# Norm 2 and the tails of the attention transposed by DMA, two weights loaded in pieces, in a decoder block on 8 cores

### Which function is being tuned?

```python
h = rmsnorm(x, norm1_g) * (1.0 + sc1) + sh1                  # norm 1
q, k, v, glu, gates = split(h @ w_in)
a = diff_attention(q, k, v, lam, rel_bias)                    # 4 heads, two softmaxes each, causal
a = rmsnorm(a, attn_sub_g) * (1.0 - lam_init)                 # over the 128 values of a head
a = a.reshape(b, s, 512) @ w_o_attn
u = causal_depthwise_conv(u_lin * sigmoid(u_gate), conv_w, conv_b)
cv = silu(layernorm(u)) @ w_o_conv + b_o_conv
y = sigmoid(g_attn) * a + sigmoid(g_conv) * cv
x = x + gt1 * (y @ w_out)
h2 = rmsnorm(x, norm2_g) * (1.0 + sc2) + sh2                  # norm 2
fg, fu = split(h2 @ w_ffn_in)                                 # 2 x 2816 columns
x = x + gt2 * ((silu(fg) * fu) @ w_ffn_out)
return rmsnorm(x, final_g)
```

### What was edited?

The transposes of norm 2 and of the chunks' tails go from TensorE to SyncE's queue, as DMAs with transpose=True from SBUF to SBUF; the PSUM banks, TensorE instructions and the tail's VectorE copy go away. Norm 2's scaling of a tile goes from GpSimd to ScalarE, and its scale and shift are applied in place on H2T in SBUF, one tile later than before. The load of w_out is cut into four pieces and that of w_ffn_out into four pieces per load, each piece between other loads of GpSimd's queue. In norm 1 the first four sums of squares come ahead of the first eviction, and the third tile of x is loaded ahead of two loads of w_ada. The load of w_o_attn moves to a fixed step.

```diff
 # TensorE
-                if g in TAIL:
-                    attn_tail(TAIL[g])
...
-                q.wait_ge(dv_an, dv_an.at(NH * 8 - 1))
+                for i in range(3):
+                    q.wait_ge(d_an[i], d_an[i].at(NH * 8 - 1 - (NH * 8 - 1 - i) % 3))
...
-                if 3 <= t <= 10:
-                    norm2_tr(0, t - 3)
...
-                        unit += 1
-                        if unit % 2 == 1 and nbg:
-                            t_ = nbg.pop(0)
-                            if t_ >= 2:
-                                norm2_tr(1, t_ - 2)
 # ScalarE
-            square1(0)
-            square1(1)
+            for t in range(4):
+                square1(t)
...
+            def norm2_xs(k):
+                q.wait_ge(po_rs, po_rs.at(2, k))
+                if k >= 2:
+                    q.wait_ge(d_tr[k % 2], d_tr[k % 2].at(k - 2))
+                e.activation(out=XSF[k % 2], in_=X1[k], func=AF.Identity,
+                             scale=rsB[:, k:k + 1]).then_inc(ac_xs.sem, ac_xs.up(k))
...
-                q.wait_ge(pe_tr, pe_tr.at(2, k))
+                q.wait_ge(d_tr[0], d_tr[0].at(k - 1))
+                q.wait_ge(d_tr[1], d_tr[1].at(k))
...
                 for kc in range(4):
-                    I = e.activation(out=H2T[:, kc, c0:c0 + 256], in_=pb[:, kc, :], func=AF.Identity,
+                    hp = H2T[:, kc, c0:c0 + 256]
+                    I = e.activation(out=hp, in_=hp, func=AF.Identity,
                                      bias=S2t[:, kc:kc + 1], scale=A2[:, kc:kc + 1])
...
-                if 3 <= t <= 10:
-                    norm2_ev(0, t - 3)
+                if 1 <= t <= 8:
+                    norm2_xs(t - 1)
+                if 4 <= t <= 11:
+                    norm2_ev(0, t - 4)
 # VectorE: an_ev (the tail's copy) is gone, norm2_ev works in place on H2T in the same way
-                if 3 <= t <= 10:
-                    norm2_ev(0, t - 3)
+                if 4 <= t <= 11:
+                    norm2_ev(0, t - 4)
 # GpSimd
-                q.wait_ge(po_rs, po_rs.at(2, k))
-                if k >= 2:
-                    q.wait_ge(pe_tr, pe_tr.at(2, k - 2))
-                e.tensor_scalar(out=XSF[k % 2], in0=X1[k], scalar1=rsB[:, k:k + 1], scalar2=None,
-                                op0=ALU.mult).then_inc(po_xs.sem, po_xs.up(2, k))
...
-            e.dma_start(out=WOUT, in_=wout3).then_inc(d_wout.sem, d_wout.up(by=16))
             for k in range(12, 16):
                 load_wg(k)
+                i = 2 * (k - 12)
+                e.dma_start(out=WOUT[:, i:i + 2, :], in_=wout3[:, i:i + 2, :]).then_inc(d_wout.sem, d_wout.up(by=16))
...
-            def load_wo(k):
+            def load_wo(k, parts=range(4)):
...
+                    f0, f1 = i * NF // 4, (i + 1) * NF // 4
+                    e.dma_start(out=WO[s_][:, f0:f1, :], in_=wfo3[:, f0:f1, nq * 256:(nq + 1) * 256]).then_inc(
+                        d_wo[s_].sem, d_wo[s_].up(*((k,) if i == 3 else (k, i)), by=16))
...
-                    if g in (3, 7):
-                        load_wo(hf * 4 + g // 4)
+                    if 1 <= g <= 8:
+                        load_wo(hf * 4 + (g - 1) // 4, [(g - 1) % 4])
 # SyncE
+                if g - 7 in CHUNK_END:
+                    k = CHUNK_END[g - 7]
+                    h, c = k // 8, k % 8
+                    q.wait_ge(ac_ant, ac_ant.at(k))
+                    e.dma_start(out=ANv[:, h, c * 256:(c + 1) * 256].rearrange("p (s n) -> p s n", n=128),
+                                in_=ant[k % 3], transpose=True).then_inc(d_an[k % 3].sem, d_an[k % 3].up(k, by=16))
...
             for t in range(8, NT):
                 load_x1(t)
-            for i in range(40, 48):
+            load_wb(40)
+
+            def norm2_tr(k):
+
+                q.wait_ge(ac_xs, ac_xs.at(k))
+                if k < 8:
+                    q.wait_ge(pe_gate, pe_gate.at('c', 7, 3))
+                else:
+                    q.wait_ge(pe_ff1, pe_ff1.at(0, NF - 1, 1, 1))
+                c0 = k % 8 * 128
+                e.dma_start(out=H2T[:, :, c0:c0 + 128], in_=XSF[k % 2], transpose=True).then_inc(
+                    d_tr[k % 2].sem, d_tr[k % 2].up(k, by=16))
+
+            for k in range(8):
+                norm2_tr(k)
+            for i in range(41, 48):
                 load_wb(i)
...
+            for k in range(8, 16):
+                norm2_tr(k)
```

More of the change, by code:

```diff
@@ L149 @@
 FILL, DONE = fill_table()
-TAIL = {g + 11: k for g, k in CHUNK_END.items()}
-NSLOT = NS + 16
+NSLOT = NS + 8
 ADA2 = {36 * (i // 2) + 18 + 12 * (i % 2): 16 + i for i in range(8)}
@@ L213, in program @@
         d_out = [sig("d_out%d" % i) for i in range(2)]
+        d_tr = [sig("d_tr%d" % i) for i in range(2)]
+        d_an = [sig("d_an%d" % i) for i in range(3)]
         po_set, po_rs, po_step = sig("po_set"), sig("po_rs"), sig("po_step")
-        po_xs, po_wb, po_pw, po_cs = sig("po_xs"), sig("po_wb"), sig("po_pw"), sig("po_cs")
+        po_wb, po_pw, po_cs = sig("po_wb"), sig("po_pw"), sig("po_cs")
         pe_gt, pe_tr, pe_v = sig("pe_gt"), sig("pe_tr"), sig("pe_v")
         pe_q, pe_glu, pe_s, pe_av = sig("pe_q"), sig("pe_glu"), sig("pe_s"), sig("pe_av")
-        pe_conv, pe_an, pe_ln = sig("pe_conv"), sig("pe_an"), sig("pe_ln")
+        pe_conv, pe_ln = sig("pe_conv"), sig("pe_ln")
         pe_gate, pe_wout, pe_ff1, pe_ff2 = sig("pe_gate"), sig("pe_wout"), sig("pe_ff1"), sig("pe_ff2")
@@ L224, in program @@
         ac_lam, ac_eb, ac_glu, ac_p, ac_o = sig("ac_lam"), sig("ac_eb"), sig("ac_glu"), sig("ac_p"), sig("ac_o")
-        ac_sq, ac_ant = sig("ac_sq"), sig("ac_ant")
+        ac_sq, ac_ant, ac_xs = sig("ac_sq"), sig("ac_ant"), sig("ac_xs")
         ac_ln, ac_var, ac_gate, ac_ff = sig("ac_ln"), sig("ac_var"), sig("ac_gate"), sig("ac_ff")
@@ L230, in program @@
                                                           sig("dv_v"), sig("dv_ht"), sig("dv_xs"))
-        dv_q, dv_u, dv_p, dv_d, dv_an = sig("dv_q"), sig("dv_u"), sig("dv_p"), sig("dv_d"), sig("dv_an")
+        dv_q, dv_u, dv_p, dv_d = sig("dv_q"), sig("dv_u"), sig("dv_p"), sig("dv_d")
         dv_conv, dv_ln, dv_u2, dv_y = sig("dv_conv"), sig("dv_ln"), sig("dv_u2"), sig("dv_y")
@@ L336, in program @@
         oS = [V(o_TMP + i * 2080, F32, 4, 129) for i in range(3)]
-        ant = [V(o_TMP + 6240 + i * 512, BF16, 2, 128) for i in range(3)]
+        ant = [V(o_TMP + 6272 + i * 512, BF16, 256) for i in range(3)]
         gluT = [V(o_TMP + 8 * KB + i * 2048, F32, 512) for i in range(2)]
@@ L484, in unit_part @@
                         I.then_inc(pe_conv.sem, pe_conv.up(4 * st + gl))
[L486 to L493, removed]
             def scores(g):
@@ L549, in _ @@
                     values_sum(g - SK)
-            late_tails = [TAIL[g] for g in range(NS + SK, NSLOT) if g in TAIL]
             banks.first, banks.of = 0, 8
@@ L576, in _ @@
                 gate_a(it)
-            for k in late_tails:
-                attn_tail(k)
             q.wait_ge(dv_set, dv_set.at('WOA'))
@@ L625, in _ @@
                 I.then_inc(pe_gate.sem, pe_gate.up('c', f, m))
[L627 to L638, removed]
             q.wait_ge(d_wout, d_wout.at())
@@ L678, in _ @@
                             gt_item(GT_F[f])
-                nbg = list(range(10)) if hf == 0 else []
                 q.wait_ge(dv_act, dv_act.at(hf, NF - 1, 1, 1))
-                unit = 0
                 for nq in range(4):
@@ L719, in norm1_ev @@
                 I.then_inc(ac_ht.sem, ac_ht.up(1, pr))
-            square1(0)
-            square1(1)
+            for t in range(4):
+                square1(t)
             for pr in range(8):
                 norm1_ev(pr)
-                for t in (range(2, 5) if pr == 0 else range(2 * pr + 3, min(2 * pr + 5, NT))):
-                    square1(t)
+                if pr < 6:
+                    square1(2 * pr + 4)
+                    square1(2 * pr + 5)
             q.wait_ge(d_bias, d_bias.at())
@@ L770, in _ @@
                     if k >= 3:
-                        q.wait_ge(pe_an, pe_an.at(k - 3))
+                        q.wait_ge(d_an[k % 3], d_an[k % 3].at(k - 3))
                     for s_ in range(2):
-                        I = e.activation(out=ant[k % 3][:, s_, :], in_=oS[k % 3][:, s_, 0:128], func=AF.Identity,
+                        I = e.activation(out=ant[k % 3][:, s_ * 128:(s_ + 1) * 128], in_=oS[k % 3][:, s_, 0:128], func=AF.Identity,
                                          scale=epi[k % 3][5][:, s_:s_ + 1])
@@ L857, in _ @@
                         k += 1
-                nbg = list(range(10)) if hf == 0 else []
+                nbg = list(range(11)) if hf == 0 else []
                 unit = 0
@@ L872, in _ @@
                                 norm2_sq(1, t_)
-                            if t_ >= 2:
-                                norm2_ev(1, t_ - 2)
+                            if 1 <= t_ <= 8:
+                                norm2_xs(8 + t_ - 1)
+                            if t_ >= 3:
```

(37 more changed lines are left out.)

### What did one profiled run look like?

One profiled execution on the slowest core, in us unless ns is written; L12 is line 12 of the kernel. 1 busy time (PEld: TensorE's weight loads), 2 busy tenths in 40 slices (PEclk: granted clock), 3 DMA queues, 4 the chain that ended last, 5 costly groups with the idle time before them and its releaser, 6 DMA issues.

```text
span 1142.0 us, 19449 instructions; the slowest of 8 cores (1119.0 to 1142.0 us)
## 1 busy us (share of the span) xinstructions
PE 1013.1 (89%) x6644; PEld 553.3 (48%) x6644; DVE 598.8 (52%) x1076; ACT 437.1 (38%) x867; POOL 312.5 (27%) x417
## 2 busy tenths in 40 slices
PE   0379998998998699998998999898999999999996
PEld 0244554454544344443444444343689644444885
DVE  5464547557354348755787744343434743333335
ACT  1362767767786335633433111111253211111121
POOL 0241526426246620011029011110184212110013
PEclk9999999999999899998999999899999999999998
DMA  8994140500142242599563069698067559592345
GB/s 284 288 187 38 24 71 2 73 22 2 38 48 29 56 56 38 67 195 256 128 185 37 1 90 139 100 139 115 1 77 101 148 74 125 75 125 37 42 62 148
DMA packets 124864, 106.22 MB, mean 93 GB/s; under 512 B 36960, under 2 KB 109920, under 8 KB 124768
## 3 DMA queue, kind: packets, MB, share of 16 engines
q0 software_dynamic: 104832, 48.24, 36.7%
q1 hardware_dynamic: 19936, 56.75, 16.3%
HBM read 140.62 MB, written 8.39 MB: 130 GB/s over the span
## 4 chain that ended last, share of the span: by engine, by line
PE 67%; DMA 11%; DVE 7%; issue 5%; POOL 4%; ACT 3%; SPq 2%; DVEq 0%; ACTq 0%; POOLq 0%
PE ps L689 12%; PE ps L670 12%; PE ps L674 12%; PE ps L473 4%; DMA mem<-w_ffn_in 4%; PE ps L466 4%; PE ps L561 4%; PE ps L528 4%; DMA mem<-w_in 3%; PE ps L608 3%; PE ps L506 3%; DMA mem<-w_adaT 2%; PE ps L481 2%; PE ps L588 2%; POOL mem L1260 2%
## 5 line engine op out<-in xcount | busy, mean ns | idle before, releaser
L670 PE MATMUL ps<-mem 128*128 128x512 bf16 x704 | 169.6, 385 | 12.6 <-DMA mem<-w_ffn_in 12.6
L758 ACT ACTIVATE mem<-ps 128x1024 bf16<-128x1024 f32 (+1 forms) x144 | 140.4, 975 | 86.2 <-PE ps L506 84.6
L674 PE MATMUL ps<-mem 128*128 128x512 bf16 x704 | 166.9, 380 | 0.0
L855 ACT ACTIVATE mem<-ps 128x512 f32<-128x512 f32 x88 | 52.5, 597 | 281.1 <-PE ps L670 281.1
L689 PE MATMUL ps<-mem 128*128 128x256 bf16 x1408 | 155.3, 273 | 2.1 <-DVE mem L1197 2.1
L689 PEld LDWEIGHTS ps<-mem 128*128 128x128 bf16 x1408 | 137.1, 98 | 19.0 <-issue 3.0
L1191 DVE SCALAR_TENSOR_TENSOR mem<-mem,ps 128x512 f32<-128x512 f32 x88 | 60.5, 687 | 157.2 <-ACT mem L855 157.2
L670 PEld LDWEIGHTS ps<-mem 128*128 128x128 bf16 x704 | 69.0, 99 | 98.4 <-issue 19.2
L674 PEld LDWEIGHTS ps<-mem 128*128 128x128 bf16 x704 | 69.0, 98 | 84.3 <-issue 1.9
L528 PEld LDWEIGHTS ps<-mem 128*128 128x128 bf16 x1088 | 73.0, 98 | 42.6 <-issue 12.8
L528 PE MATMUL ps<-mem 128*128 128x129 bf16 x1088 | 85.4, 221 | 6.6 <-DVE mem L989 5.2
(11 more groups left out here) (128 smaller groups left out, 1389.5 us busy)
## 6 DMA issues: line engine op xcount, KB each, us to landing
mem<-w_ffn_in POOLq DMA_DIRECT2D x44, 512.0 KB, 10.5
mem<-x SPq DMA_DIRECT2D x32, 512.0 KB, 12.6
mem<-w_adaT SPq DMA_DIRECT2D x32, 512.0 KB, 6.1
mem<-w_ffn_out POOLq DMA_DIRECT2D x8, 1408.0 KB, 17.1
mem<-w_adaT SPq DMA_DIRECT2D x8, 1024.0 KB, 17.3
mem<-w_in POOLq DMA_DIRECT2D x32, 256.0 KB, 9.2
out<-mem SPq DMA_DIRECT2D x64, 128.0 KB, 2.2
mem<-mem SPq DMA_DIRECT2D x32, 128.0 KB, 4.0
```

Of the source, the lines that this page charges most:

```text
L670: I = e.matmul(bank(ba), lhsT=w[:, kc, fi * 128:(fi + 1) * 128], rhs=H2T[:, kc, sl], start=(kc == 0), stop=(kc == 7))
L674: I = e.matmul(bank(bu), lhsT=w[:, kc, 256 + fi * 128:256 + (fi + 1) * 128], rhs=H2T[:, kc, sl], start=(kc == 0), stop=(kc == 7))
L758: e.activation(out=PT[g % 4][:, :, 0:n], in_=two_banks(g)[:, :, 0:n], func=AF.Exp, scale=0.125).then_inc(ac_p.sem, ac_p.up(g))
```

### How fast was the old version?

| | before |
|---|---|
| median of 3 runs | 1139.9 us (1139.11 to 1141.45) |
| the profiled execution | 1143.53 us, span 1142.0 us on its slowest core |
| spans of the 8 cores | 1119.0 to 1142.0 us |
| busy: PE, DVE, ACT, POOL | 1013.1, 598.8, 437.1, 312.5 us |
| granted TensorE clock of core 0 | 0.986 |
| DMA queue of GpSimd's loads | 48.24 MB written, 36.7% of the engines' span |
| DMA queue of SyncE | 56.75 MB, 16.3% |

### Faster or slower?

New time over old: 0.9546, so faster.

The kernel takes 1087.8 us (median of 4 runs, 1087.23 to 1089.34) where it took 1139.5 us (1138.74 to 1141.45): a ratio of 0.9546, 95% interval 0.9529 to 0.9562. That is 51.7 us less, more than the forecast's 33 and just under its range. Executions in which the cores of one die ran at a lower clock than the others are left out of every time given here.

The account below looks back on a forecast made before the run. TensorE was taken to bound nearly all of the kernel; instructions and waits taken off it summed to about 40 us, less 7 us for the transposing transfers, giving 1107 us, range 1090 to 1137.

Parts of the forecast that it names:

- the term for the attention's tails: Chunks' tails in the attention: up to 8.8 us of TensorE and 1.7 us of waits; 5 us counted as gain.
- Norm 1's start: Start of the kernel, norm 1: a gain of 1 or 2 us.
- The weight loads in pieces: Wait for w_in behind w_out's load, 5.7 us, plus about 2 us at half clock; w_ffn_in waits give back 7 us.
- Norm 2 in w_out's stretch: w_out's stretch: 256 matmuls need 55.3 us where it took 69; without transposes waiting for GpSimd's scaling, 13 us less.
- The 6 us forecast for norm 2 in the first half's w_ffn_out: First half's w_ffn_out: 704 matmuls are 76.8 us of 83, so 6 us less.
- the forecast's own warning, that ScalarE may be only two tiles ahead of the transfers: Norm 2's transposing transfers: ScalarE's limited lead; above about 4 us per tile w_ffn_in starts later.
- The allowance of 7 us against the transposing transfers: 7 us taken off the gain for transfers queued behind loads of x and sharing DMA engines with weight loads.
- Norm 2's transfers, feared at 8 us each: At 8 us or more per transpose, TensorE stands some 25 us after w_out, as long again later: about 1155 us; slower 0.13.

### Why was the prediction too careful?

The direction was right and the time was not: 1107 us were forecast with a range of 1090 to 1137, and 1087.8 were measured. Stages are compared below by the mean of the eight cores, "the mean core".

**The largest single cause of the measured gain is a PSUM bank, 16.4 us on the mean core, and the forecast did not have it.** The step that failed is the term for the attention's tails. The forecast priced the two transposes at the end of each chunk by their own time on TensorE and counted 5 us for all of them; the attention became 29.3 us shorter, 307.4 to 278.1 us. In the kernel before, the tails shared two PSUM banks with the units of projection, GLU and convolution that fill in between the scores. After a tail the next unit was given the bank that the last unit had just filled, and TensorE stood until VectorE or ScalarE had emptied it. With the changed kernel and one bank given away at each tail, nothing written to it, the attention took 16.4 us longer again, and the kernel 1104.7 us instead of 1087.8. The transposes and copies themselves were about 6 us, near the forecast: with the tails moved to transfers as the only change, the attention lost 22.4 us, 6.0 more than the bank. The waits were on the page of waits before the change, 16 us in all, but under the lines of the units and of their evictions, so the forecast did not connect them with the tails.

**A second part of the attention's gain was not priced at all.** The load of w_o_attn now comes behind the shift of the convolution's input, so that TensorE waits 2.3 us for this input and not 9.1. With the load put back to its early place the attention took 7.8 us more and the kernel 1095.4 us. The three parts, 16.4, 6.0 and 7.8, come to 30.2 us where 29.3 were measured.

**Norm 1's start was forecast at 1 or 2 us and gave 6.5.** With the old order put back (two sums of squares ahead of the first eviction, the third tile of x behind all of w_ada), the start took 93.1 us and not 86.4, and the kernel 1095.4 us. TensorE's waits for the scaled tiles went from 53.3 us in nine waits to 44.7 in two: in the old order the sums of squares of tiles 2 to 4 stood behind an eviction that waits for all of w_ada, and the tiles then came one by one.

**The weight loads in pieces were sized nearly right on the mean core and too small on the slowest.** The forecast had 5.7 and 2 us for the wait for w_in behind the whole w_out load, and 7 for w_ffn_in. With whole loads put back, the second gates took 5.4 us more and the first w_ffn_in 8.3 us more on the mean core, but 9.5 and 11.7 us more on the slowest. The kernel took 1111.4 us on another chip, 0.9704 of the kernel before there, where the changed kernel has 0.9546: about 18 us (13 to 24 by the ends of the two intervals), as much in the kernel's time as the bank's 16.9. The reason is that some cores wait longer for the same load than others. The spans of the eight cores lay within 23 us before, within 8 us after, and within 23 us again with whole loads. The last matmuls of the eight cores start 47.2 us earlier on average, and the median time of the kernel fell by 51.7 us: the other 4.5 us come from the slowest cores.

**Norm 2 in w_out's stretch was right in its floor and 3 us too large in its gain.** 55.3 us of matmuls were forecast, and the stretch takes 55.2 us; it had taken 65.5 us on the mean core, not the 69 us of the window, which began before the first matmul of w_out.

**The 6 us forecast for norm 2 in the first half's w_ffn_out did not come.** From first to last matmul the stretch took 84.4 us on the mean core, where it had taken 83.4. The transposes and their waits are gone, but TensorE then came earlier to the fourth and last column block of w_ffn_out, waited 4.3 us for it on the slowest core, and came back at a granted clock of 0.50 over the first 4 us and 0.82 over the next 6:

```profile
825.24 22.26 PE L659 MATMUL ps<-mem 128*128 128x256 bf16 x176 [4.31 <-DMA mem<-w_ffn_out]
```

```profile
802.45 1.15 ACT L791 ACTIVATE mem<-mem 128x1024 bf16<-128x1024 f32 x1 [2.40 <-DMA mem<-mem]
...
806.66 1.06 ACT L784 ACTIVATE mem<-mem 128x1024 bf16<-128x1024 f32 x1
...
807.95 0.19 POOL L1209 TENSOR_TENSOR mem<-mem 128x1 f32<-128x1 f32 x1 [6.88 <-ACT mem L784]
...
808.78 3.46 POOL L1375 DMA_DIRECT2D mem<-w_ffn_out  x4
```

At 109 ns each at full clock, 176 matmuls are 19.2 us, so another 3 us went there. The block was issued 45.6 us into the stretch and landed at 62; before, 48.1 and 61. Its four pieces follow each other with no other load between, and they are not the cause: with whole loads it was issued at 45.7, landed at 63, and TensorE waited 5.6 us. The second group of lines shows what held the issue. GpSimd issues it behind its own work for norm 2's last tile; for that it waited 6.9 us for ScalarE's sum of squares (L784), and ScalarE had just waited for a transposing transfer (L791). TensorE had freed the buffer after 352 matmuls, by an estimate at 38.4 us into the stretch, 7 us before the issue. So the forecast's own warning, that ScalarE may be only two tiles ahead of the transfers, seems to have reached TensorE here, through GpSimd's order. This is read from the trace; a kernel with this load ahead of norm 2's last tiles was not tried.

**The allowance of 7 us against the transposing transfers was of the right kind and fell in another place.** Norm 2's transfers, feared at 8 us each, landed after 3.7 us in the median in w_out's stretch (2.8 to 10.1) and held up nothing on TensorE. In the first half's w_ffn_out the last six took 9.4 to 10.3 us beside weight loads, with the effect just told. The larger price was paid at the last chunk's tail, which no term had: its transfer landed after 10.6 us where 2.3 is the median, TensorE stood for 12.6 us on the slowest core (9.2 to 12.6 over the cores) and came back at a granted clock of 0.50 (eight matmuls in 3.6 us, not 1.73), and the first gates took 11.8 us more. With the w_o_conv load, and the w_in loads behind it, held back until that transfer had landed, it landed after 2.3 us, the wait was 4.3 us and the stage 8.2 us shorter; the kernel took 1081.4 us, 0.9451 of the kernel before on its chip. The Trainium skill, "DMA: Bandwidth & Descriptors", section "Issuing engines are not separate DMA queues", says that transfers of all issuing engines "will ultimately run on the same 16 DMA engines and interleave with each other"; by that rule a small transfer on SyncE's queue can be late beside a large load on GpSimd's, and the two runs agree, 10.6 us against 2.3.

In sum, on the mean core: 6.5 at the start, 29.3 in the attention, 6.0 in the second gates, 10.3 in w_out and 7.4 in w_ffn_in, less 11.8 in the first gates and 0.5 in the rest, make the 47.2 us.

### What carries over to other kernels?

An instruction that borrows a buffer from a ring can cost more than its own time: count whose turn it takes, and look for the price in the waits of the ring's other users on their evictions. A small transfer that the next stage waits for should be issued ahead of the large weight loads of other queues, not beside them. On an engine that issues loads in order with its own work, a wait of that work delays the loads behind it, so follow a slower helper through to the next load. Where all cores load the same weights, the slowest core sets the time, so price a wait by its worst core, and read the spread of the cores in the profile.

### What did the runs show of the hardware?

A transposing transfer from SBUF to SBUF landed 2.3 us after its issue for 64 KB (median of 32) and 2.8 us at best for 256 KB, and its issue kept SyncE's sequencer for 1.16 and 1.22 us in the median. The 192 KB between the two sizes cost 0.5 us, so by these two numbers about 2.1 us would be a fixed part, an estimate. The Trainium skill, "DMA: Bandwidth & Descriptors", section "Latency and other measured facts", gives an effective 261 GB/s for a transpose whose middle dimension is not contiguous, and about 350 to 400 where it is. By that page the 192 KB would be an estimated 0.5 to 0.8 us, and the 0.5 us measured here agree best with the upper figure. With the transposing transfers the packets of SyncE's queue went from 19936 to 46048, for 6.3 MB more. Beside weight loads in flight from GpSimd's queue six transfers of 256 KB took 9.4 to 10.3 us, and the last of 64 KB 10.6 us.
